# Even layer of a hybrid trunk: mixer work placed between the units of the in-projection, and the out-projection's units reordered

### What is the reference?

```python
# x: (1, 256, 1024) float32; layer 0 (even), layer 1 (odd) has other mixers
def even_layer_mixer(h, w_in, w_out, ...):
    a_q, a_k, a_v, b_q, b_f, b_i, b_g = _split(h @ w_in, EVEN_SPLITS)   # 512 128 128 512 512 512 512
    o_a = sliding_window_sink_attention(a_q, a_k, a_v, ...)  # mixer A: 8 heads, 2 key heads, window of 2 chunks of 64
    o_b = hgrn2_recurrence(b_q, b_f, b_i, b_g, ...)          # mixer B: 4 heads of 128
    return jnp.concatenate([o_a, o_b], axis=-1) @ w_out      # (256 x 1024) @ (1024 x 1024)

def hgrn2_recurrence(q, f_logit, i, g, lower_bound, out_gain):
    f = lb + (1.0 - lb) * sigmoid(f_logit)
    # S_t = diag(f_t) S_{t-1} + (1 - f_t) i_t^T,   o_t = S_t^T silu(q_t)
    return rms_norm(o, out_gain) * silu(g)

# every layer: x + mixer(rms_norm(x)), then x + hierarchical_moe(rms_norm(x))
```

### Which lines change?

It places layer 0's mixer work between the units of in-projection chunks 3 to 7, in one written order for each engine. Mixer B's levels write only the 64 columns of each block that the level's mask can fill, in one PSUM bank in place of two; level 1's factors are made from the forget gate and not by an exponent. The softmax reads scores from PSUM, takes the query's norm as the exponent's scale and the row's sum from the same instruction, and divides ahead of the transposes; attention's output is written transposed. Mixer B's output gain moves into the out-projection's weights, its gate becomes one Silu. Of the out-projection, the two attention units of chunks 0 and 1 come first, then their mixer B units, then chunk 2. Some passes go from VectorE to ScalarE or POOL, and mixer tiles move to weight slot 0 and other places.

```diff
--- before.py
+++ after.py
-OUT_UNITS = ([(c, j) for c in range(3) for j in range(4)],
+OUT_UNITS = ([(c, j) for c in (0, 1) for j in (0, 1)] + [(c, j) for c in (0, 1) for j in (2, 3)] + [(2, j) for j in range(4)],
...
+            done(nc.scalar.activation(hi, raw, ACT.Copy, scale=BCOLG if scaled(i, j) else 1.0), "unit_hi")
...
+        def scaled(i, j):
+
+            return plan[i][:2] == (0, "out") and j >= 2
 
...
@@ ScalarE @@
+            def softmax_exp(i):
+
+                act.wait_ge(sem("a_mx"), i + 1)
+                b = (4, 2)[i]
+                for n in range(8):
+                    c = 8 * i + n
+                    nc.scalar.activation(SB[:, i, n, :], PS[:, b + n // 4, (n % 4) * P:(n % 4 + 1) * P], ACT.Exp,
+                                         scale=ARQ[:, c:c + 1], bias=ANB[:, c:c + 1], accum_out=ADEN[:, c:c + 1])
+                done(nc.scalar.activation(ASM[:, 8 * i:8 * i + 8], ASM[:, 8 * i:8 * i + 8], ACT.Exp), "a_P")
...
+            def output_gate():
+                act.wait_ge(sem("proj_ev"), proj_total[0])
+                done(nc.scalar.activation(TB[:, :, 512:], TB[:, :, 512:], ACT.Silu), "b_tg")
+
+                nc.scalar.activation(ADEN[:, 0:1], CT[:, 0:1], ACT.Exp)
...
+            split(3, 0, 1)
+            bounds_exp()
+            split(3, 2)
+            evacuate(0, 2)
+            split(3, 3)
+            split(4, 0, 1)
+            log_forget()
+            split(4, 2, 3)
+            act.wait_ge(sem("mask"), 3)
+            evacuate(0, 3)
+            split(5, 0, 1)
             b_exp(2)
+            split(5, 2, 3)
             b_exp(3)
...
+            split(6, 0)
+            evacuate(0, 4)
+            qk_squares()
+            q_rows(0)
+            split(6, 1)
+            q_rows(1)
             b_exp(4)
...
+            split(6, 2, 3)
+            k_rows()
+            b_exp(5)
+            evacuate(0, 5)
+            split(7, 0, 1)
+            swapped_values()
+            split(7, 2)
+            softmax_exp(0)
+            b_exp(6)
+            split(7, 3)
+            b_exp(7)
+            evacuate(0, 6)
+            out_splits(0, 1)
+            probs_T(0)
+            out_splits(2)
+            softmax_exp(1)
+            out_splits(3)
+            b_exp(8)
+            own_state()
+            evacuate(0, n0)
+            probs_T(1)
+            first_state()
+            out_splits(4)
+            lhs_hi(1, A_PIECES)
+            squares(0)
+            squares(1)
+            output_gate()
+            out_splits(5, 6, 7)
+            lhs_hi(1, B_PIECES)
+            out_splits(8, 9, 10, 11)
...
@@ VectorE @@
+                c = 2 ** L
+                sh = [P, 8, P // c, c // 2]
+                m1 = mask(L - 1).rearrange("p (m c) -> p m c", c=c)[:, :, c // 2:]
+                done(nc.vector.copy_predicated(at8.rearrange("p n (m c) -> p n m c", c=c)[:, :, :, c // 2:],
+                                               m1.unsqueeze(1).to_broadcast(sh),
+                                               PS[:, 6 + L % 2, :].rearrange("p (n m c) -> p n m c", n=8, c=c // 2)), "b_cp")
...
+            split(3, 0, 1)
+            bounds()
+            split(3, 2, 3)
+            keys_and_queries()
+            split(4, 0, 1)
+            first_factors()
+            scan()
+            diagonal()
+            split(4, 2, 3)
+            b_factors(2)
+            split(5, 0, 1)
+            b_factors(3)
+            split(5, 2)
+            b_place(1)
+            qk_sums()
+            split(5, 3)
+            split(6, 0)
+            b_place(2)
+            b_factors(4)
+            normed_keys()
+            split(6, 1)
+            b_factors(5)
+            split(6, 2, 3)
+            softmax_max(0)
+            split(7, 0)
+            b_place(3)
+            split(7, 1)
+            b_place(4)
+            softmax_norm(0)
+            split(7, 2)
+            b_factors(6)
+            split(7, 3)
+            softmax_max(1)
+            b_place(5)
+            b_factors(7)
+            out_splits(0)
+            b_place(6)
+            softmax_norm(1)
+            b_factors(8)
+            out_splits(1, 2, 3, 4)
+            lhs_lo(1, A_PIECES)
+            head_sums(0)
+            head_sums(1)
+            gated_rows(0)
+            gated_rows(1)
+            out_splits(5, 6, 7)
+            lhs_lo(1, B_PIECES)
+            out_splits(8, 9, 10)
+            out_add(0, 0)
+            out_splits(11)
+            out_add(0, 1)
...
@@ TensorE @@
             def b_level(L):
+
                 pe.wait_ge(sem("b_ml"), L)
                 if L >= 2:
                     pe.wait_ge(sem("b_cp"), L - 1)
-                b = 4 + 2 * (L % 2)
-                m = ML[:, L % 2, :]
+                m, c = ML[:, L % 2, :], 2 ** L
                 for i in range(NT):
                     for h in range(4):
                         fr = m[:, h * T + i * P:h * T + (i + 1) * P]
-                        last = mm(PS[:, b + i, h * P:(h + 1) * P], fr, fr, start=True, stop=True)
+                        n = 4 * i + h
+                        last = mm(PS[:, 6 + L % 2, CH * n:CH * (n + 1)].rearrange("p (m c) -> p m c", c=c // 2),
+                                  KH[:, h, i * P:(i + 1) * P] if L == 1 else fr,
+                                  fr.rearrange("p (m c) -> p m c", c=c)[:, :, c // 2:], start=True, stop=True)
                 done(last, "b_mm")
...
+            def attention_T():
+
+                pe.wait_ge(sem("a_PTS"), 2)
+                pe.wait_ge(sem("a_vs"), 2)
+                pe.wait_ge(sem("proj_ev"), proj_total[0])
+                for g in range(2):
+                    out4 = PS[:, g, :].rearrange("p (a t) -> p a t", a=2)
+                    for i in range(NT):
+                        for half in range(2):
+                            v = VS if (i, half) == (1, 0) else TA[:, i, 640:768]
+                            ts = slice((2 * i + half) * CH, (2 * i + half + 1) * CH)
+                            for par in range(2):
+                                n = 4 * par + 2 * g
+                                last = mm(out4[64 * par:64 * par + 64, :, ts], v[:, g * 64:(g + 1) * 64],
+                                          PTS[:, i, n:n + 2, half * CH:(half + 1) * CH], start=True, stop=True)
+                    done(last, "hT_ps")
...
+            units(3, 0, 1, 2, 3)
+            diagonal()
+            units(4, 0)
+            b_level(1)
+            units(4, 1, 2)
+            q_T(0)
+            units(4, 3)
+            b_level(2)
+            units(5, 0)
+            q_T(1)
+            units(5, 1)
+            b_level(3)
+            units(5, 2)
+            k_T()
+            units(5, 3)
+            scores(0)
+            units(6, 0)
+            b_level(4)
+            units(6, 1, 2)
+            b_level(5)
+            units(6, 3)
+            probs_T(0)
+            units(7, 0)
+            scores(1)
+            units(7, 1)
+            b_level(6)
+            units(7, 2)
+            own_state()
+            units(7, 3)
+            probs_T(1)
+            first_state()
+            attention_T()
+            recurrence_out(0)
+            recurrence_out(1)
+            pe.wait_ge(sem("hT_lo"), 5)
+            out_units(0, (0,))
+            pe.wait_ge(sem("hT_lo"), 6)
+            out_units(0, (1, 2, 3))
+            pe.wait_ge(sem("mix"), 2)
+            lhs(lambda i, k: TB[:, i, k * P:(k + 1) * P], lambda i: None, B_PIECES)
+            pe.wait_ge(sem("hT_lo"), 7)
+            out_units(0, (4,))
+            pe.wait_ge(sem("hT_lo"), 8)
+            out_units(0, (5, 6, 7))
             pe.wait_ge(sem("proj_ev"), outs_before[0, "out", 1])
             router_T(0, (0, 1, 2))
-            project(pe, 0, "out", 2)
+            out_units(0, (8, 9, 10, 11))
```

More of the change, by code:

```diff
@@ L56 @@
 SPILL_SLOT = 2
-NTD_SLOT = 0
+NTD_SLOT = 1
 OV_DVE = 3 * G * E + 3
@@ L203, in program @@
         ML = m.take("ML", [P, 2, 4 * T])
-        m = Map(ov, ov + 2 * UNITS * UNIT * 4)
+        PTS = at("PTS", [P, NT, 8, P], mix + (2 * 768 + 2 * 1024 + 4 * T) * 4)
+        m = Map(base, base + SLOT * 4)
         AT = m.take("AT", [P, NT, 4, P])
+        QT = m.take("QT", [P, 4, T])
+        KTT = m.take("KTT", [P, 2, T])
         AXB = m.take("AXB", [P, 4, P])
[L208 to L215, removed]
         SQA = at("SQA", [P, NT, 640], hh)
         KD = at("KD", [P, NT, 2, 2, 64], hh + NT * 640 * 4)
+        SB = at("SB", [P, NT, 8, P], hh)
+        SQB = at("SQB", [P, NT, 4, P], gb)
+        VS = ROWS[:, :]
         m = Map(mix, END)
@@ L305, in program, with slot_at, before @@
         layers = (stop + 1) // 2
+        def slot_at(i):
+            return i % SLOTS if i < slot_of[0, "out", 0] else (i + 1) % SLOTS
+        def before(i):
+            return max(e for e in range(i) if slot_at(e) == slot_at(i))
         block = ctx.enter_context(nc.Block())
@@ L327, in bank_of @@
                 return ((4, 5), (0, 1), (2, 3))[0 if c == 4 else 1 + (c - 5) % 2][n]
```

(255 more changed lines are left out.)

251 lines of the change are left out of this document (58 added, 193 removed).

### What does the profiler show before the change?

How to read it: one execution, slowest core, us unless ns; L and a number is a source line. 1 busy time by engine, 2 the same in 40 slices (tenths; PEclk the granted TensorE clock), 3 DMA queues, 4 the chain that set the end, 5 groups by cost and what they waited for, 6 DMA issues and landing times.

```text
span 607.1 us, 12163 instructions
## 1 busy us (share of the span) xinstructions
PE 551.1 (91%) x5178; PEld 454.1 (75%) x5178; DVE 338.2 (56%) x601; ACT 248.4 (41%) x470; POOL 79.8 (13%) x99
## 2 busy tenths in 40 slices
PE   6999987679989999978999999999989879999975
PEld 6999976679666654635998999899879766754631
DVE  3557659964543344337799655556646563344335
ACT  5556364435323332315654633443434433332311
POOL 6600253310100000002100380000110100000000
PEclk9999998879788999989999989999999989999989
DMA  9995300016979999999756342000013999999993
GB/s 326 269 369 182 119 2 1 0 70 235 406 274 412 408 362 412 409 409 362 250 188 207 91 158 70 1 3 4 1 70 112 397 366 399 408 401 411 409 408 123
DMA packets 55672, 144.23 MB, mean 238 GB/s; under 512 B 4276, under 2 KB 29072, under 8 KB 55488
## 3 DMA queue, kind: packets, MB, share of 16 engines
q1 hardware_dynamic: 54496, 141.88, 61.9%
q0 software_dynamic: 944, 1.48, 1.2%
q10 hardware_dynamic: 176, 0.07, 0.1%
HBM read 142.36 MB, written 1.05 MB: 236 GB/s over the span
## 4 chain that ended last, share of the span: by engine, by line
PE 78%; DVE 12%; ACT 5%; issue 3%; POOL 1%; DMA 1%; ACTq 0%; DVEq 0%
PE PS L1900 11%; PE PS L1861 7%; PE PS L530 7%; PE PS L532 7%; PE PS L531 6%; PE PS L1922 5%; PE PS L1936 4%; PE PS L566 3%; PE PS L568 3%; PE PS L567 3%; PE PS L1937 2%; PE PS L2199 2%; DVE WL L526 2%; PE PS L2220 2%; DVE SL L1146 2%
## 5 line engine op out<-in xcount | busy, mean ns | idle before, releaser
L526 DVE TENSOR_TENSOR WL<-RAW,WH 128x768 fp32r<-128x768 f32 (+2 forms) x96 | 84.7, 920 | 43.4 <-ACT WH L520 43.0
L530 PE MATMUL PS<-WH,HTH 128*128 128x384 f32 (+2 forms) x272 | 90.4, 332 | 3.1 <-DVE HTL L1138 1.4
L532 PE MATMUL PS<-WH,HTL 128*128 128x384 f32 (+2 forms) x272 | 89.1, 328 | 0.0
L531 PE MATMUL PS<-WL,HTH 128*128 128x384 f32 (+2 forms) x272 | 88.9, 327 | 0.0
L1138 DVE TENSOR_TENSOR X<-PS,X 128x512 f32<-128x512 f32 (+2 forms) x84 | 53.9, 664 | 52.2 <-PE PS L1937 36.1
L520 ACT ACTIVATE WH<-RAW 128x768 fp32r<-128x768 f32 (+2 forms) x96 | 71.2, 791 | 12.8 <-PE PS L532 10.1
L530 PEld LDWEIGHTS PS<-WH,HTH 128*128 128x128 f32 x272 | 52.0, 191 | 4.7 <-DVE HTL L1138 2.2
L531 PEld LDWEIGHTS PS<-WL,HTH 128*128 128x128 f32 x272 | 52.0, 191 | 0.0
L532 PEld LDWEIGHTS PS<-WH,HTL 128*128 128x128 f32 x272 | 51.8, 190 | 0.0
L901 ACT ACTIVATE SIL<-PS,MW 128x128 f32<-128x128 f32 x18 | 6.6, 367 | 110.4 <-PE PS L1900 100.8
L566 PE MATMUL PS<-HTH,WH 128*128 128x256 f32 x160 | 45.7, 286 | 0.2 <-DVE HTL L1146 0.2
(11 more groups left out here) (355 smaller groups left out, 1086.2 us busy)
## 6 DMA issues: line engine op xcount, KB each, us to landing
RAW<-moe_w_gate SPq DMA_DIRECT2D x32, 512.0 KB, 7.8
RAW<-moe_w_up SPq DMA_DIRECT2D x32, 512.0 KB, 8.4
RAW<-moe_w_down SPq DMA_DIRECT2D x32, 512.0 KB, 13.1
XG<-moe_w_gate SPq DMA_DIRECT2D x32, 512.0 KB, 8.9
XG<-moe_w_up SPq DMA_DIRECT2D x32, 512.0 KB, 10.0
XD<-moe_w_down SPq DMA_DIRECT2D x32, 512.0 KB, 14.0
RAW<-od_w_in SPq DMA_DIRECT2D x9, 1536.0 KB, 7.2
RAW<-ev_w_in SPq DMA_DIRECT2D x5, 1536.0 KB, 15.5
```

The lines of the kernel that those rows point to most:

```text
L526: done(nc.vector.tensor_tensor(out=lo, in0=raw, in1=hi.bitcast(F32), op=ALU.subtract), "unit_lo")
L530: nc.tensor.matmul(ps, ah, bh, start=start, stop=False)
L531: nc.tensor.matmul(ps, ah, bl, start=False, stop=False)
L532: return nc.tensor.matmul(ps, al, bh, start=False, stop=stop)
```

### How fast was the old version?

| | |
|---|---|
| median of 3 runs | 611.22 us (611.0 to 614.2) |
| the profiled execution's own time | 608.84 us |
| its span | 607.1 us |
| PE busy | 551.1 us, 91% |
| PEld busy | 454.1 us, 75% |
| DVE busy | 338.2 us, 56% |
| ACT busy | 248.4 us, 41% |
| POOL busy | 79.8 us, 13% |
| DMA | 144.23 MB, mean 238 GB/s |
| chain that ended last, by engine | PE 78%, DVE 12%, ACT 5%, issue 3% |

### What was predicted before the run?

Bound: TensorE's summed work, 42.4 + 37.4 = 79.8 us, about 71 after savings; with 5 of waits from 34 us, the out-projection starts at 110, 19 us earlier. With 1 us exposed, net gain 18: 593 us, range 584 to 604.

### Did it help?

Run time went down by 3.0%.

| | before | after |
|---|---|---|
| median | 611.22 us (611.0 to 614.2) | 594.24 us (592.41 to 594.75) |
| the profiled execution's own time, its span | 608.84, 607.1 us | 592.41, 590.5 us |
| first out-projection matmul of layer 0 | 129.06 us | 107.04 us |
| second four experts' weights asked for, behind the out-projection | 153.29 us | 132.49 us |
| spill weights of layer 1's MoE asked for | 494.61 us | 474.07 us |

The ratio of the runs is 0.9701, 95% interval 0.9672 to 0.973 (that of the two medians is 0.972): faster by 3%. The last four lines are starts in the two traces; they show a gain of 22.0 us at the out-projection, 20.8 behind it, 20.5 late in layer 1 and 16.1 at the end.

A forecast was written before the change was run, and what follows sets the result against it.

The forecast's parts named there:

- TensorE's sum as the new bound: In-projection and mixers of layer 0, merged: bound by TensorE's busy times added up, 42.4 + 37.4 = 79.8 us.
- 71 us of work: TensorE from 34 us to the out-projection: 79.8 us, less half-column levels and mixer B's transposes moved behind its first units.
- 5 of waits: Before the out-projection: 5 us added because written orders on four queues never mesh, putting its start at 110 us.
- Half the columns: Mixer B's levels: half of the columns take about 6 us from the 12.9 us of that line.
- The clock was named only as a danger: In-projection: weight splits wait behind mixer steps, TensorE stalls, its clock falls; at 22 us cost, 615 us; slower 0.03.
- The stated range: Whole kernel: 584 to 604 us, for waits of 0 to 15 us.
- VectorE isn't the limit: In-projection and mixers: VectorE's 71.5 us loses some 15 through halved placing and dropped or moved passes.
- the placing was to be halved: VectorE's work in the two merged stretches: half of the placing's 7.8 us comes off.
- Mixer B's tail behind the attention units: Out-projection start: four attention units, about 8 us, cover squares to transposed lhs; 1 us stays exposed for Silu's table loads.
- router, MoE and layer 1 only shift, since weight transfers start from the same slots' release: Stages behind layer 0's out-projection: they only move earlier; net gain 18 us.

### Why was the prediction right in its sum, and where its steps missed?

The main cause of the 3% is the merging: TensorE works on the in-projection's products while mixer results pass between VectorE, ScalarE and POOL. With TensorE's mixer steps put back behind the in-projection and all else of the change left in place, the kernel took 612.83 us against 594.24, and the out-projection started 18.7 us later (125.70 against 107.04 us). Of these, 9.7 us are the same TensorE products running longer (78.9 us busy against 69.1; granted clock 0.65 in the mixers, 0.98 merged) and 9.0 are waits. The 18.7 may overstate the merging a little: 5.7 us of those waits are for keys whose root on POOL ran later than in the kernel before.

The step that named TensorE's sum as the new bound held. It forecast 71 us of work and 5 of waits from 34 us on, and an out-projection at 110 us. Measured were 69.1 us of work, 3.9 of waits, and a start at 107.04: 22.0 us earlier, where 19 was forecast. Its parts were less good. Half the columns were to save 6 us in the levels and saved 1.5 (12.9 to 11.4 us), of which only 0.9 is due to the columns: at full clock a level of 16 products takes 1.90 us where it took 2.05. Every product still loads 128x128 weights in 0.19 us, which fits as the cause and isn't tested. That the sum came out near all the same is in part luck, as two gains stood in no term of it. Mixer B's 24 output products took 4.4 us before, at a granted clock of 0.65, and 2.9 after, at 1.00; attention's output, written transposed, takes 32 products in place of 64, 2.7 us in place of 4.1. The clock was named only as a danger; it was a part of the gain. The stated range has a slip of its own: waits of 0 to 15 us in place of 5 give 588 to 603 us by this sum, not 584 to 604.

"VectorE isn't the limit" held for the whole stretch (61.6 of 73 us), though some 15 us were to come off its 71.5 and 9.9 did; the placing was to be halved and went from 7.8 to 5.5 us, as two of its six passes kept their old length of 1.31 us. It did not hold for the first part, where VectorE was busy for 25.2 us of the 26 from 34 to 60 us. There it worked beside POOL, and both ran slower than alone (below). The only long wait of TensorE, 3.6 us at 67.6 to 71.2, came from this side: a sum on VectorE, a root of 4.15 us on POOL, and the scaling of the keys.

Mixer B's tail behind the attention units was priced well: they were to take 8 us and took 8.35, and 1 us was to stay exposed, against a measured wait of 1.2. With mixer B's transposes put ahead of those units the kernel took 602.86 us, some 8 us more than the changed kernel. The Silu adds to that tail: its table load of 1.28 us and the one behind it lie in the stretch that the units cover. The Trainium skill, in "ScalarE: Activation LUTs", section "What ACT_TABLE_LOAD costs", states 1283 ns for the load and about 1380 ns of drain; the trace agrees with the first, and shows no drain of that length here, as the Silu starts at 108.98 us, right at the end of the load that began at 107.69.

The step that failed is "router, MoE and layer 1 only shift, since weight transfers start from the same slots' release". They don't. Mixer tiles now live in weight slot 0, so from layer 0's out-projection on each chunk moves up by one slot. In layer 1 the last out-projection chunk thus sits in slot 0, which the transfer queue waits for first; the first experts' weights, of which one pair had left at 439.82 us before and the rest from 464.63, all leave from 448.78 on, though the stage itself comes 20.5 us earlier. From 448.8 to 497.3 us the transfers run at 397 GB/s with a DMA share of 1.00, and TensorE waits 4.0 us ahead of the third pass of experts and then runs that pass at a granted clock of 0.65 (5.58 us; 3.59 at 1.00). Asking for the same weights in the order in which the slots come free took the kernel to 588.23 us, and its trace lost that wait and the slow pass, 6.0 us; so the wait is taken as one for these weights, though the trace names no releaser for it. The shift of the slots alone, in the kernel before, cost 4.3 us (615.08 us against 610.79, the median of all 19 runs of the kernel before). The queue's part is one of program order: the Trainium skill, in "DMA: Bandwidth & Descriptors", section "Anatomy of one DMA — SWDGE (gpsimd) path", says, of GpSimd's path, that a wait on a semaphore takes place on the issuing sequencer and that the DMA engines themselves do not wait; the trace agrees for the queue here, SyncE's, as nothing behind the wait for slot 0 was issued before 448.78 us.

So 593 us came out as near 594.24 as it did by luck, because two misses cancel: 3 us more gained at the out-projection, and 4 to 5 lost behind it (20.8 us of gain there, 16.1 at the result's first store). What stays open is what the merging is worth apart from the clock: 9.7 of the 18.7 us are busy time at the slower clock, but slower products also delay the engines that wait for them, and no run kept the clock up without the merging.

### What carries over to other kernels?

A stage in which no engine is full can be bound by hand-overs. Here making its passes cheaper moved its end by 3.4 us, at a lower clock, while placing it between the units of a stage that fills TensorE hid it, at the price of the two stages' TensorE work added up, and kept the granted clock at 0.98. A buffer that moves to another slot also moves what the queue in program order waits for first, here 400 us later in another layer: for each changed slot, look when it comes free and where in the queue its next transfer stands. When an operand becomes ready in halves, take the units of the ready half first and count whether they outlast the other half's tail.

### What did the runs show of the hardware?

VectorE and POOL slowed one another where VectorE read two SBUF tiles and POOL read SBUF too. VectorE and POOL of the changed kernel (start, length, engine, what), side by side in time, and then a pass without the other engine: for VectorE behind the dots, for POOL in the last fence, from the kernel before, with VectorE idle:

```profile
52.40 1.38 DVE L1225 TENSOR_TENSOR ML<-DL,TQ 128x512 f32<-128x512 f32 x1 [0.32 <-ACT DL L998]
53.71 1.53 DVE L1225 TENSOR_TENSOR ML<-DL,KH 128x512 f32<-128x512 f32 x1
...
74.62 0.69 DVE L1225 TENSOR_TENSOR ML<-DL,KH 128x512 f32<-128x512 f32 x1
```

```profile
51.23 2.00 POOL L716 TENSOR_TENSOR DL<-LB 128x512 f32<-128x512 f32 x1
53.20 1.49 POOL L717 TENSOR_TENSOR DL<-LB 128x512 f32<-128x512 f32 x1
```

```profile
75.21 1.04 POOL L693 TENSOR_TENSOR DL<-LB 128x512 f32<-128x512 f32 x1 [11.14 <-DVE LB L1431]
```

The same product takes 0.69 us alone and 1.38 to 1.53 beside POOL, and POOL's difference 1.04 us alone and 1.49 to 2.00 beside VectorE. It isn't always both: at 68.48 us POOL's difference took 1.06 us beside VectorE's scalings of the keys. The Trainium skill, in "SBUF — State Buffer", section "SBUF: two separate sides", says that a VectorE operation with two SBUF inputs and a GpSimd one that reads SBUF take a shared port pair by turns, each holding it for a whole instruction; the trace agrees roughly, as 0.69 + 1.04 = 1.73 us lies near what one of each takes beside the other. No run here changed this by itself.
